# Two transformer blocks on one core: the second block's RMS norms applied behind the weight products

## The chip, the core and the metric

One of the eight cores of a Trainium2 chip runs the whole program as one launch. The metric is device time in microseconds (us), the median of three runs. A profiled execution was taken of the same program; the span from its first to its last instruction is a little shorter than its own device time.

## What is computed

The input is x, 512 tokens by 1024 features, in float32. A first block (attention with compressed, windowed and indexed branches, then a squared-ReLU feed-forward layer of width 4096) is followed by a second one, which is what the change touches:

```
x = x + 0.5 * swiglu(rms_norm(x, norm_ffn1), gate1, up1, down1)
h = rms_norm(x, norm_mix);  p = h @ w_in
q, k, v, rw_in = split(p)              # 512, 512, 512 and 1792 columns
o_sb = stick_breaking_attention(rms_norm per head(q), rms_norm per head(k), v)
o_rw = rwkv7_time_mix(rw_in)           # a recurrence over the tokens
x = x + concat(o_sb, o_rw) @ w_out
x = x + 0.5 * swiglu(rms_norm(x, norm_ffn2), gate2, up2, down2)
rms_norm(x, g) = x * (1 / sqrt(mean(x*x) + 1e-6)) * g
```

The inverse root is one number per token, so it can be taken out of a product with a weight matrix, whose sum runs over the features. The feed-forward width of the second block is 2816, which is 22 tiles of 128.

## The kernel before

Activations lie with features on the 128 partitions and the 512 tokens along the free axis. x is eight such tiles (`x[:, k, :]`). Every float32 product of weights is made of three matmuls on numbers of shorter mantissa (`product`, L342 to L346): high weights by high activations, high by low, low by high. So each weight tile is split into a high half (ScalarE, `split`, L1041, a copy at L1050) and a low half (VectorE, `lo`, L1495, a subtraction at L1502), and each activation tile as well: `hs[:, 0]` is the high half, `hs[:, 1]` the low one. One product tile of 128 output features is 8 feature tiles k by 3 matmuls, 24 in all; a down tile has 11 feature tiles and 33.

Weights come by DMA from the sync queue into a ring of four slots in the order of `weight_stream` (L108), and are split into three double slots (`SPLIT`). `ahead(name, n)` (L1054, L1506), called by ScalarE and VectorE at fixed places of their programs, splits the tile three places behind tile n. Its high half waits for TensorE to have finished tile n (`parts_done`), its low half waits for the high one. The order of work on each engine is written out by hand, and each engine works strictly through its own list; a semaphore wait holds up everything behind it.

A norm of the second block goes as follows. ScalarE squares each x tile (`squares`, L1061), and TensorE sums over the partitions with an all-ones matrix: all eight squares for `g1` (`norm`, L398, matmul at L386), or, for `mix` and `g2`, a sum that GpSimd has added up (`add_squares`, L2106) and the last square (`late_sumsq`, L390, matmuls at L394 and L396). ScalarE takes Ln and Exp (`root`, L1070, at L1066 and L1067) into `rstd`. Then `normalize` (L1523) on VectorE forms x times gain times rstd in `ht` (L1531), ScalarE writes the high half (`norm_high`, L1074, at L1080), VectorE the low half (L1541), for k from 0 to 7, and TensorE follows k by k with the first two product tiles together (`gemms`, L352, with `ready`).

Behind `g1` and `g2` run the gate and up tiles (`swiglu_gemms`, L613): per pair of tiles ScalarE takes Silu of the gate's bank (L1246), VectorE multiplies by the up bank (L1796), ScalarE copies the high half of the hidden tile (L1249) and VectorE makes its low half (L1799). After 11 pairs come eight down tiles, each added to x by VectorE (`add_to_x`, L1803, at L1806), and then the same for the other half.

Behind `mix` come eight tiles of q and k (L644). For each one ScalarE squares the bank (L1264), TensorE sums per head (`head_norm`, L638, at L641), ScalarE takes Ln and Exp with the 1e-6 as bias (L1269), VectorE multiplies into `qk2` (L1823). Four tiles of v follow token-major (`token_gemm`, L364; copied at L1274); it needs banks 0 to 3, which the last `qk2` frees. Then 14 tiles of the recurrence's input `u` (L920), with the attention's twelve steps (`sb_step`) written in between: ScalarE scales the bank into `u` (L1367), VectorE adds the shifted bank (`token_mix`, L1874, at L1877), and TensorE may use the bank again. From the tile with n = 9 on, VectorE also prepares the recurrence (L1891 to L1921), and TensorE turns values (`turn_values`, L731, at L735) as soon as a token mix is done.

Of the kernel before, what the change touches and what calls it, by code (L numbers as in the profile page):

```python
# [135 lines left out]
def build(nc, xt, consts, cols, pos, ada, ada_late, mats, extra, out):  # L136
    ctx = ExitStack()
    with ctx:
# [76 lines left out]
        rstd = tmp[:, 4, :]  # L215

# [30 lines left out]

        def hid_at(part, k):
            return hids[:, part, k, :]
# [18 lines left out]
        unmixed = gates.rearrange("p t c -> p (t c)")[:, 0:14]  # L268
        AT = [area(at * K, (4, T)) for at in (32, 44)]
# [33 lines left out]
        HNORMS = ["pre1", "f1", "g1", "mix", "g2"]  # L303

# [8 lines left out]
        def _(pe):  # L313
# [38 lines left out]
            def gemms(outs, kc, src, ready=None):  # L352

                ws = [take(name, P, full, value) for name, b, full, value in outs]
                for k in range(kc):
                    if ready and ready[1] + k >= 0:
                        pe.wait_ge(S(ready[0]), ready[1] + k + 1)
                    for w, (name, b, full, value) in zip(ws, outs):
                        mm = product(bank[:, b, :], [v[:, k, :] for v in w], [src(part, k) for part in (0, 1)],
                                     k == 0, k == kc - 1)  # L360
                        if k == kc - 1:
                            mm.then_inc(S(full), 1)

# [26 lines left out]
            def late_sumsq(tag):  # L390
# [3 lines left out]
                pe.matmul(bank[:, 4, :], const("ones"), sq[:, 0, :], start=True, stop=False)  # L394
                pe.wait_ge(S("sq"), KD * (NORMS.index(tag) + 1))
                pe.matmul(bank[:, 4, :], const("ones"), sq[:, KD - 1, :], start=False, stop=True).then_inc(S("ms"), 1)  # L396
# [213 lines left out]
            norm("g1")  # L610


            def swiglu_gemms(m, i, tag=None):  # L613

                for half in range(2):
                    for n in range(NG):
                        b = 2 * (n % 2)
                        v = NG * (2 * (int(m) - 1) + half) + n + 1
                        claim(b, "silu", v)
                        claim(b + 1, "gated", v)  # L620
                        if n == 0 and half == 0:
                            gemms([("gate" + m, 0, "gate_full", v), ("up" + m, 1, "gate_up_full", v)], KD, h_at,
                                  ("h", KD * HNORMS.index("g" + m)))
                        else:
                            gemm("gate" + m, b, KD, h_at, "gate_full", v)
                            gemm("up" + m, b + 1, KD, h_at, "gate_up_full", v)
# [5 lines left out]
                if tag:  # L632
                    late_sumsq(tag)

            swiglu_gemms("1", 0, "mix")
# [8 lines left out]
            for n in range(8):  # L644
                claim(n % 4, "qk2", n + 1)
                if n == 1:
                    gemms([("w_in2", i, "qk_full", i + 1) for i in (0, 1)], KD, h_at, ("h", KD * HNORMS.index("mix")))
                elif n > 1:
                    gemm("w_in2", n % 4, KD, h_at, "qk_full", n + 1)
                if n >= 1:  # L650
                    head_norm(n - 1)
# [1657 lines left out]
```

## Time and profile before

| | |
|---|---|
| runs | 1993.13, 1993.29, 1999.71 us; median 1993.29 us |
| the profiled execution | 1992.02 us; its span 1989.9 us |
| TensorE matmuls busy | 1854.4 us, 93% of the span |
| VectorE, ScalarE, GpSimd busy | 874.4, 681.2, 136.6 us |
| mean granted TensorE clock | 0.971 of full speed |
| read from HBM | 168.33 MB, 86 GB/s over the span |

How to read it: a matmul's busy time overlaps its neighbour's, so TensorE's share says that something was in flight and not that the engine ran at its peak. What the other engines do costs time only where TensorE waits for it, or where it is itself the last to finish in a stage. The timeline gives the start and duration of each instruction, and the brackets behind it the idle time of its engine before it and what ended that time. [...]

### The profile page before, as it was taken

What the parts mean: (1) busy time and instruction counts of PE and PEld (TensorE: products, weight loads), DVE (VectorE), ACT (ScalarE), POOL (GpSimd) and SP (SyncE); (2) the same over time, 40 slices, a digit from 0 to 9 for tenths busy, and PEclk for the clock granted to TensorE, in tenths of its full rate; (3) what the DMA queues carried; (4) which work ended last, traced back from release to release, by engine and by line L of the source; (5) the groups of instructions that cost most, each with busy time, mean ns of one, the idle gap of its engine ahead of it and who ended that gap; (6) DMA issues with size and microseconds to landing.
All of it is one profiled execution on the core that took longest, in us unless ns stands there. A gap on an engine that the chain in (4) does not pass through costs nothing. (4 is left out here: it accounts for less than half of the span.)

```text
span 1989.9 us, 27544 instructions
## 1 busy us (share of the span) xinstructions
PE 1854.4 (93%) x11644; PEld 1427.3 (72%) x11644; DVE 874.4 (44%) x1393; ACT 681.2 (34%) x1046; POOL 136.6 (7%) x109
## 2 busy tenths in 40 slices
PE   5899988979999999899999988999789899999999
PEld 2566655758888886688888866665588578888887
DVE  5266776364334344533333343244755543333332
ACT  3225446343223233322122324466322342212221
POOL 0013434200000002000000010000000010000000
PEclk8999999989999999999999999999899899999999
DMA  9672110112222222123123212111000122322230
GB/s 378 214 249 101 33 28 32 54 45 104 95 96 96 95 96 85 53 97 126 64 99 109 99 53 85 53 43 44 21 4 4 54 84 96 115 86 85 96 132 38
DMA packets 44474, 176.13 MB, mean 89 GB/s; under 512 B 5568, under 2 KB 5824, under 8 KB 41024
## 3 DMA queue, kind: packets, MB, share of 16 engines
q1 hardware_dynamic: 44352, 174.38, 24.9%
q8 instruction: 92, 1.51, 0.3%
q14 instruction: 30, 0.25, 0.0%
HBM read 168.33 MB, written 2.10 MB: 86 GB/s over the span
## 5 line engine op out<-in xcount | busy, mean ns | idle before, releaser
L344 PE MATMUL bank<-hs,wsp 128*128 128x512 f32 x1368 | 554.7, 405 | 21.2 <-DVE hs L1541 11.5
L1050 ACT ACTIVATE wsp<-ring 128x1024 fp32r<-128x1024 f32 (+2 forms) x244 | 268.7, 1104 | 842.6 <-PE bank L346 840.6
L345 PE MATMUL bank<-hs,wsp 128*128 128x512 f32 x1368 | 539.7, 395 | 0.0
L346 PE MATMUL bank<-hs,wsp 128*128 128x512 f32 x1368 | 539.4, 394 | 0.0
L1502 DVE TENSOR_TENSOR wsp<-ring,wsp 128x1024 fp32r<-128x1024 f32 (+2 forms) x244 | 312.0, 1281 | 421.8 <-ACT wsp L1050 421.7
L344 PEld LDWEIGHTS bank<-hs,wsp 128*128 128x128 f32 x1368 | 261.0, 191 | 102.9 <-issue 41.2
L345 PEld LDWEIGHTS bank<-hs,wsp 128*128 128x128 f32 x1368 | 261.5, 191 | 55.8 <-issue 3.6
L346 PEld LDWEIGHTS bank<-hs,wsp 128*128 128x128 f32 x1368 | 260.8, 191 | 56.0
L346 PE MATMUL bank<-hids,wsp 128*128 128x512 f32 x608 | 241.3, 397 | 0.0
L345 PE MATMUL bank<-hids,wsp 128*128 128x512 f32 x608 | 241.3, 397 | 0.0
L344 PE MATMUL bank<-hids,wsp 128*128 128x512 f32 x608 | 241.2, 397 | 0.0
L346 PEld LDWEIGHTS bank<-hids,wsp 128*128 128x128 f32 x608 | 114.7, 189 | 27.7
L345 PEld LDWEIGHTS bank<-hids,wsp 128*128 128x128 f32 x608 | 114.7, 189 | 27.7
L344 PEld LDWEIGHTS bank<-hids,wsp 128*128 128x128 f32 x608 | 114.7, 189 | 27.7
L2109 POOL TENSOR_TENSOR arena<-arena 128x512 f32<-128x512 f32 x24 | 43.2, 1802 | 1212.0 <-ACT arena L1062 1212.0
L1806 DVE SCALAR_TENSOR_TENSOR x<-bank,x 128x512 f32<-128x512 f32 x40 | 27.7, 691 | 174.7 <-PE bank L346 174.7
L1796 DVE TENSOR_TENSOR tmp<-tmp,bank 128x512 f32<-128x512 f32 x44 | 30.2, 687 | 128.5 <-PE bank L346 128.5
L1158 ACT ACTIVATE arena<-arena,smin 128x512 f32<-128x512 f32 (+3 forms) x96 | 53.1, 554 | 76.3 <-DVE smin L1669 76.2
L496 PE MATMUL bank<-cst,arena 128*128 128x128 f32 x240 | 40.1, 299 | 26.8 <-ACT arena L1166 10.8
L496 PEld LDWEIGHTS bank<-cst,arena 128*128 128x128 f32 x240 | 27.5, 149 | 44.9 <-ACT tmp L1145 13.0
L406 PE MATMUL bank<-arena,c 128*32 128x512 f32 x176 | 27.1, 697 | 25.1 <-DMA arena<-ada 15.1
L1758 DVE TENSOR_TENSOR arena<-arena,bank 128x512 f32<-128x512 f32 x24 | 16.5, 688 | 73.8 <-PE bank L346 73.8
(313 smaller groups left out, 1800.4 us busy)
## 6 DMA issues: line engine op xcount, KB each, us to landing
ring<-m_gate SPq DMA_DIRECT2D x44, 512.0 KB, 3.4
ring<-m_up SPq DMA_DIRECT2D x44, 512.0 KB, 3.4
ring<-m_down SPq DMA_DIRECT2D x32, 704.0 KB, 4.1
ring<-m_w_in SPq DMA_DIRECT2D x38, 512.0 KB, 3.5
arena<-ada_late SPq DMA_DIRECT2D x16, 1024.0 KB, 5.9
ring<-m_w_up SPq DMA_DIRECT2D x32, 512.0 KB, 3.4
ring<-m_w_down SPq DMA_DIRECT2D x32, 512.0 KB, 3.4
ring<-m_w_out SPq DMA_DIRECT2D x16, 512.0 KB, 3.6
```

The lines of the kernel that those rows point to most:

```text
L344: pe.matmul(out, lhs[0], rhs[0], start=start, stop=False)
L345: pe.matmul(out, lhs[0], rhs[1], start=False, stop=False)
L346: return pe.matmul(out, lhs[1], rhs[0], start=False, stop=stop)
L406: mm = pe.matmul(bank[32 * j:32 * j + 32, 7, :], c32[:, k, :], tile[:, n * T:(n + 1) * T], start=(k == 0), stop=(k == KD - 1), skip_group_ ...
L496: mm = pe.transpose(bank[:, b, (c + k) * P:(c + k + 1) * P], soft[p % 4][:, e, k * P:(k + 1) * P], const("ident"))
L1050: act.activation(wsp[:, s % SPLIT, 0, 0:size], ring[:, i % RING, 0:size], ACT.Copy)\
L1158: act.activation(soft[p % 4][:, e, 0:kv], soft[p % 4][:, e, 0:kv], ACT.Exp, scale=-1.0, bias=smin[:, n:n + 1], accum_out=ssum[:, n:n + 1]) ...
L1502: dve.tensor_tensor(wsp[:, s % SPLIT, 1, 0:size], ring[:, i % RING, 0:size], wsp[:, s % SPLIT, 0, 0:size].bitcast(F32), ALU.subtract).then ...
L1758: ins = dve.tensor_tensor(ybuf[:, nn, :], ybuf[:, nn, :], bank[:, nn % 4, :], ALU.add)
L1796: dve.tensor_tensor(f, f, bank[:, 2 * (nn % 2) + 1, :], ALU.mult).then_inc(S("gated"), 1)
L1806: dve.scalar_tensor_tensor(out=x[:, nn, :], in0=bank[:, nn % 4, :], scalar=scale, in1=x[:, nn, :], op0=ALU.mult, op1=ALU.add).then_inc(S(" ...
L2109: pool.tensor_tensor(sq[:, 0, :], sq[:, 0, :], sq[:, k, :], ALU.add).then_inc(S("sq_sum"), 1)
```

## The change

For all three norms of the second block the split now takes x times gain (`unscaled_high` on ScalarE, an Identity with the gain as scale, and `unscaled_low` on VectorE), without the inverse root, as soon as an x tile is final. TensorE starts the next product without waiting for the root; the summing matmuls stand between or behind the first product tiles. `g1` sums its squares k by k inside the first two tiles (`sums`); for `mix` and `g2` the sum is behind the first tile.

The inverse root is applied to what comes out. For each gate tile, VectorE multiplies the bank by `rstd` into `ftmp` (counted by `scaled`) and Silu reads that; each product of gate and up gets a second multiplication by `rstd`. For q and k the root cancels in the per-head norm but for the 1e-6, which VectorE adds to the bank of the per-head sums as 1e-6 times 64 times the mean square (`unscaled`). For v the root is needed per token on the partitions: TensorE turns `rmix` into four columns (bank 6, behind tile 2 of q and k), VectorE copies them, and ScalarE's copy of v takes them as scale. For each of the 14 u tiles VectorE multiplies the bank in place by `rmix` before ScalarE and the token mix read it. In `swiglu` the order on VectorE changes: the low half of the weights that `ahead("up", n)` asks for now stands ahead of the multiplication by the up bank, and the whole loop waits for the root first.

Two tiles move because x times gain is now written while the tile before is still being read: the recurrence's output goes to `orw`, and half of g2's input to `h2a`; g2's squares go to `sq2`.

```diff
@@ TensorE
-            def gemms(outs, kc, src, ready=None):
+            def gemms(outs, kc, src, ready=None, sums=None):
...
+                    if sums:
+                        sumsq(sums, k)
...
-            norm("g1")
+            def swiglu_gemms(m, i, src):
...
-                        claim(b, "silu", v)
-                        claim(b + 1, "gated", v)
+                        claim(b, "scaled", SCALED["g" + m] + NG * half + n + 1)
+                        claim(b + 1, "gated", 2 * v - 1)
+                        ready = ("h", KD * HNORMS.index("g" + m)) if n == 0 and half == 0 else None
+                        if m == "1" and ready:
+                            gemms([("gate1", 0, "gate_full", v), ("up1", 1, "gate_up_full", v)], KD, src, ready, "g1")
                         else:
+                            gemm("gate" + m, b, KD, src, "gate_full", v, ready)
+                            if ready:
+                                late_sumsq("g2")
+                            gemm("up" + m, b + 1, KD, src, "gate_up_full", v)
...
             for n in range(8):
                 claim(n % 4, "qk2", n + 1)
-                if n == 1:
-                    gemms([("w_in2", i, "qk_full", i + 1) for i in (0, 1)], KD, h_at, ("h", KD * HNORMS.index("mix")))
...
+                gemm("w_in2", n % 4, KD, h_at, "qk_full", n + 1, ("h", KD * HNORMS.index("mix")) if n == 0 else None)
+                if n == 0:
+                    late_sumsq("mix")
+                if n == 2:
+                    pe.wait_ge(S("rms"), NORMS.index("mix") + 1)
+                    claim(6, "scaled", SCALED["mix"] + 9)
+                    for t in range(NT):
+                        mm = pe.matmul(bank[:, 6, t:t + 1], rmix[:, t * P:(t + 1) * P], const("ident")[:, 0:1],
+                                       start=True, stop=True)
+                    mm.then_inc(S("r_turned"), 1)
@@ ScalarE
+            def unscaled_high(k, dst, g):
+                act.activation(dst(0, k), x[:, k, :], ACT.Identity, scale=vec(g, k)).then_inc(S("h_hi"), 1)
...
-                        act.wait_ge(S("gate_full"), v + 1)
...
-                        act.activation(ftmp[:, n % 2, :], bank[:, 2 * (n % 2), :], ACT.Silu).then_inc(S("silu"), 1)
+                        act.wait_ge(S("scaled"), SCALED["g" + m] + NG * half + n + 1)
+                        act.activation(ftmp[:, n % 2, :], ftmp[:, n % 2, :], ACT.Silu).then_inc(S("silu"), 1)
...
-                act.wait_ge(S("qk_ms"), n + 1)
+                act.wait_ge(S("scaled"), SCALED["mix"] + n + 1 + (n > 1))
...
-                act.wait_ge(S("u_full"), n + 1)
+                act.wait_ge(S("scaled"), SCALED["u"] + n + 1)
@@ VectorE
+            def unscaled_low(tag, k, dst, g):
+                dve.wait_ge(S("h_hi"), KD * HNORMS.index(tag) + k + 1)
+                dve.scalar_tensor_tensor(out=dst(1, k), in0=x[:, k, :], scalar=vec(g, k), in1=dst(0, k).bitcast(F32),
+                                         op0=ALU.mult, op1=ALU.subtract).then_inc(S("h"), 1)
...
+                    if tag == "2" and nn:
+                        unscaled_low("g1", nn - 1, h_at, "norm_ffn1_2")
                     own("x_post")
...
             def swiglu(m, i):
+                dve.wait_ge(S("rms"), NORMS.index("g" + m) + 1)
...
+                        dve.wait_ge(S("gate_full"), v)
+                        if v > 2:
+                            dve.wait_ge(S("hid2"), v - 2)
+                        dve.tensor_tensor(f, bank[:, 2 * (nn % 2), :], rstd, ALU.mult).then_inc(S("scaled"), 1)
+                        ahead("up" + m, NG * half + nn)
                         dve.wait_ge(S("silu"), v)
                         dve.wait_ge(S("gate_up_full"), v)
                         dve.tensor_tensor(f, f, bank[:, 2 * (nn % 2) + 1, :], ALU.mult).then_inc(S("gated"), 1)
-                        ahead("up" + m, NG * half + nn)
+                        own("gated")
+                        dve.tensor_tensor(f, f, rstd, ALU.mult).then_inc(S("gated"), 1)
...
+                dve.wait_ge(S("qk_ms"), nn + 1)
+                dve.scalar_tensor_tensor(out=bank[:, 4 + nn % 2, :], in0=unscaled, scalar=EPS * DH,
+                                         in1=bank[:, 4 + nn % 2, :], op0=ALU.mult, op1=ALU.add).then_inc(S("scaled"), 1)
...
+                dve.wait_ge(S("u_full"), n + 1)
+                dve.tensor_tensor(bank[:, n % 2, :], bank[:, n % 2, :], rmix, ALU.mult).then_inc(S("scaled"), 1)
                 ahead("w_in2", 8 + n, ("w_in2", 21))
                 token_mix(n)
```

## Rows read from the trace of the kernel before

**Rows 1.** TensorE waits: waiter, whom it waited for, us in total, times, longest

```profile
PE bank L344 <- DVE hs L1541: 11.5, 3, 3.8
```

**Rows 2.** Timeline, 789 to 821 us: start, duration, engine, line; [idle before it]

```profile
789.41 0.69 DVE L1766 TENSOR_TENSOR arena<-arena,tmp 128x512 f32<-128x512 f32 x1 [1.93 <-ACT tmp L1067]
...
790.92 0.69 DVE L1766 TENSOR_TENSOR arena<-arena,tmp 128x512 f32<-128x512 f32 x1
...
803.36 0.69 ACT L1066 ACTIVATE tmp<-bank,epsc 128x512 f32<-128x512 f32 x1 [1.22 <-PE bank L386]
...
807.15 0.77 PE L344 MATMUL bank<-hs,wsp 128*128 128x512 f32 x1 [3.84 <-DVE hs L1541]
...
814.69 1.28 ACT L1239 ACT_TABLE_LOAD   x1
...
820.72 0.39 PE L344 MATMUL bank<-hs,wsp 128*128 128x512 f32 x1
```

**Rows 3.** By stretch: PE, PEld, DVE, ACT, POOL busy; granted clock; DMA share, GB/s

```profile
807.00:810.00 3.00, 2.85 (x7) 2.30 (x8) 3.00 (x6) 1.26 (x2) 0.00 (x0) 0.50 0.02 5
810.00:813.00 3.00, 3.00 (x10) 2.35 (x9) 3.00 (x6) 1.49 (x3) 0.00 (x0) 0.56 0.00 0
```

**Rows 4.** Timeline of TensorE: four summing products against a constant, two instructions each

```profile
1561.49 3.60 PE L1011 MATMUL bank<-arena,cst 128*128 128x512 f32 x8
```

**Rows 5.** Timeline of TensorE around the mixer's norm

```profile
1172.91 1.02 PE L394 MATMUL bank<-arena,cst 128*128 128x512 f32 x2
...
1194.42 1.13 PE L641 MATMUL bank<-tmp,cst 128*128 128x512 f32 x2 [1.01 <-ACT tmp L1264]
```

**Rows 6.** Timeline around the last norm: weight splits, the squares' sum, a later tile

```profile
1604.56 1.06 ACT L1050 ACTIVATE wsp<-ring 128x1024 fp32r<-128x1024 f32 x1 [3.86 <-PE bank L346]
...
1610.00 1.06 ACT L1050 ACTIVATE wsp<-ring 128x1024 fp32r<-128x1024 f32 x1 [3.86 <-PE bank L346]
...
1615.18 1.02 PE L394 MATMUL bank<-arena,cst 128*128 128x512 f32 x2
...
1634.43 0.39 PE L344 MATMUL bank<-hs,wsp 128*128 128x512 f32 x1
```

**Rows 7.** Groups by line: the column turns of the first block

```profile
L415 PE MATMUL bank<-cst,arena 128*128 128x4 f32 x24 | 3.8, 284 | 1.0 <-ACT arena L1085 1.0
```

**Rows 8.** Timeline, where the first half's down tiles begin

```profile
929.52 0.40 PE L344 MATMUL bank<-hids,wsp 128*128 128x512 f32 x1
...
931.20 1.63 DVE L1502 TENSOR_TENSOR wsp<-ring,wsp 128x1408 fp32r<-128x1408 f32 x1 [0.72 <-ACT wsp L1050]
```

**Rows 9.** Timeline of TensorE at the end of the eight q and k tiles

```profile
1236.68 2.07 PE L641 MATMUL bank<-tmp,cst 128*128 128x512 f32 x2 [3.06 <-ACT tmp L1264]
...
1241.22 0.76 PE L344 MATMUL bank<-wsp,hs 128*128 128x512 f32 x1 [2.48 <-DVE arena L1823]
```

**Rows 10.** Groups by line, VectorE, 1270 to 1398 us: weights' low halves

```profile
L1502 DVE TENSOR_TENSOR wsp<-ring,wsp 128x1024 fp32r<-128x1024 f32 x10 | 12.3, 1225 | 30.7 <-ACT wsp L1050 30.7
```

**Rows 11.** Timeline of the last u tiles: PSUM evictions, token mixes, TensorE's turns

```profile
1402.06 0.69 ACT L1367 ACTIVATE arena<-bank,gates 128x512 f32<-128x512 f32 x1 [3.15 <-PE bank L346]
...
1406.73 0.75 DVE L1877 SCALAR_TENSOR_TENSOR arena<-bank,col,arena 128x511 f32<-128x511 f32 x1
...
1418.85 0.75 DVE L1877 SCALAR_TENSOR_TENSOR arena<-bank,col,arena 128x511 f32<-128x511 f32 x1 [2.00 <-ACT arena L1367]
...
1419.65 0.66 PE L735 MATMUL bank<-cst,arena 128*128 128x128 f32 x4 [1.70 <-DVE arena L1877]
...
1428.54 0.75 DVE L1877 SCALAR_TENSOR_TENSOR arena<-bank,col,arena 128x511 f32<-128x511 f32 x1
...
1429.35 0.66 PE L735 MATMUL bank<-cst,arena 128*128 128x128 f32 x4 [2.02 <-DVE arena L1877]
```

**Rows 12.** Busy time by stretch in the same tail, columns as in Rows 3

```profile
1418.00:1421.00 3.00, 1.35 (x6) 0.69 (x6) 0.75 (x1) 1.34 (x3) 0.00 (x0) 1.00 0.00 0
1428.00:1432.00 4.00, 2.65 (x23) 1.52 (x23) 2.00 (x6) 1.75 (x4) 0.00 (x0) 0.81 0.01 2
```

More of the change, by code:

```diff
@@ L303, in build @@
         HNORMS = ["pre1", "f1", "g1", "mix", "g2"]
+        SCALED = {"g1": 0, "mix": 2 * NG, "u": 2 * NG + 9, "g2": 2 * NG + 23}
         last = {}
@@ L1212, in post @@
                     root("post" + tag)
-            def pre(tag, ready, at, add=None):
-                for k in range(KD):
-                    act.wait_ge(S(ready), at + k + 1)
-                    squares(tag, k, x[:, k, :])
-                root(tag)
-                norm_high(tag, add)
-            post("1", "w_out", 1, 0)
-            pre("f1", "x_post", 0, lambda k: mod[:, 24 + k:25 + k])
+            def unscaled_high(k, dst, g):
+                act.activation(dst(0, k), x[:, k, :], ACT.Identity, scale=vec(g, k)).then_inc(S("h_hi"), 1)
+            post("1", "w_out", 1, 0)
+            for k in range(KD):
+                act.wait_ge(S("x_post"), k + 1)
+                squares("f1", k, x[:, k, :])
+            root("f1")
+            norm_high("f1", lambda k: mod[:, 24 + k:25 + k])
             for q in range(FF1_PARTS):
@@ L1233, in _, with silu @@
                 post("2", "w_down", FF1_PARTS, q)
-            pre("g1", "x_post", KD)
-            def silu(m, i, tag=None):
+            for k in range(KD):
+                act.wait_ge(S("x_post"), KD + k + 1)
+                unscaled_high(k, h_at, "norm_ffn1_2")
+                squares("g1", k, x[:, k, :])
+            root("g1")
+            def silu(m, i):
                 for half in range(2):
@@ L1253, in silu @@
                         ahead("down" + m, 2 * n + half)
-                        if tag and half:
+                        if half and m == "1":
                             act.wait_ge(S("x_added"), KD * (i + half) + n + 1)
-                            squares(tag, n, x[:, n, :])
-            silu("1", 0, "mix")
-            root("mix")
-            norm_high("mix")
+                            unscaled_high(n, h_at, "norm_mix_2")
+                            squares("mix", n, x[:, n, :])
+            silu("1", 0)
+            act.wait_ge(S("ms"), NORMS.index("mix") + 1)
+            do(act.activation(unscaled, bank[:, 4, :], ACT.Identity, scale=1.0 / D, bias=epsc[:, 0:1]))
+            do(act.activation(rmix, unscaled, ACT.Ln))
+            act.activation(rmix, rmix, ACT.Exp, scale=-0.5).then_inc(S("rms"), 1)
+            own("rms")
             for n in range(8):
@@ L1800, in swiglu, with add_to_x @@
                            .then_inc(S("hid2"), 1)
-                    add_to_x(i + half, 0.5, "down" + m, 2, half)
-            def add_to_x(i, scale, name, n_parts, part):
+                    add_to_x(i + half, 0.5, "down" + m, 2, half, ("mix", h_at, "norm_mix_2") if half and m == "1" else None)
+            def add_to_x(i, scale, name, n_parts, part, after=None):
                 for nn in range(KD):
@@ L1807, in add_to_x @@
                                              op0=ALU.mult, op1=ALU.add).then_inc(S("x_added"), 1)
+                    if after and nn == KD - 1:
+                        unscaled_low(after[0], nn, *after[1:])
                     ahead(name, n_parts * nn + part)
+                    if after and nn < KD - 1:
+                        unscaled_low(after[0], nn, *after[1:])
                 dve.wait_ge(S("x_added"), KD * (i + 1))
             swiglu("1", 0)
-            normalize("mix", lambda k: vec("norm_mix_2", k))
             do(dve.tensor_scalar(sbg[:, 0:1], vec("sb_q"), DH ** -0.5, None, ALU.mult))
```

69 lines of the change are left out of this document (38 added, 31 removed).

## The prediction, made before the change was run

> **What bounds the kernel now.** I read the busy times first: TensorE has something in flight nearly all the time and no other engine half of it, so a gain can only come from stretches in which TensorE waits or runs slowly. The list of its waits says where this change can act: three waits, 11.5 us together, for the first low half that `normalize` makes [rows 1]. The timeline at each of the three shows more than the wait. At `g1` the rows to see are the restart at 807.15 and the third product tile's first matmul at 820.72 [rows 2]: 48 matmuls in 13.57 us. At the pace elsewhere, a tile of 24 in 5.44 us (two weight splits one w_out2 tile apart [rows 6]), they take 10.9. The rest is the clock: after the wait it is granted at 0.50, and in the next 3 us at 0.56 [rows 3], so at half speed for 2.6 us of the first stretch's 2.85 busy ones and on to about 812.6. So the unit of the sum is the time from the end of one stage's products to a later tile, not the wait.
>
> **g1.** Now VectorE does two operations per x tile, 1.51 us [rows 2]; `unscaled_low` adds one of the kind that takes 0.75 [rows 11], about 2.25 a tile. The first low half comes behind the second x tile: 789.41 + 1.51 + 1.51 + 0.7 = 793.1. TensorE starts there; per k it has six matmuls (1.36 us) and a summing product of 0.9 (3.60 for four [rows 4]), so 8 x 2.26 = 18.1 us. VectorE's pace is the same to a hundredth; its last low half, behind 789.41 + 1.51 + 6 x 2.25 and the last tile's own 3 us, comes at 807.4, which alone would let TensorE end at 809.7. TensorE binds, since it starts cold. The half clock, 5.5 us as in the rows of before, costs half of that, 2.7. End: 793.1 + 18.1 + 2.7 = 813.9 instead of 820.72, a gain of 6.8. Bounds: no cold start, 9.5; lower, 4.8, if the fourth tile's weights come 2 us late. For these the chain from the sum is Ln, Exp, table load, split, low half: 0.69 + 0.69 + 1.28 [rows 2] + 1.06 [rows 6] + 1.23 [rows 10], with the hops some 5.3 us, under a tile of 5.44. It just holds.
>
> **mix.** TensorE's last down product ends at 1172.91, and head sum 0 starts at 1194.42 [rows 5]. After the change: tile 0 (5.44), the two late summing products (1.8), tile 1 (5.44) = 12.7, ending at 1185.6. x's last tile needs an addition (0.69), a split that is in its way (1.06), the high and the low half (0.69, 0.75), 3.2 us, and tile 0 asks for it after 21 of its matmuls, 4.8 us: covered by 1.6. The gain is 8.8, less the four turns of `rmix`. Their nearest row is 284 ns per instruction with two per turn [rows 7]: 8 x 0.28 = 2.3 busy and at least 1.5 where they overlap; I take 1.8. Net 7.0 (6.5 to 7.3).
>
> **g2.** From 1615.18 to 1634.43 [rows 6], 19.25 us, against the same 12.7: a gain of 6.6 (6.2 to 6.8).
>
> **The tail of q and k.** Per tile a VectorE operation of 0.75 stands between the per-head sum and Ln. For six tiles it has a whole product tile as cover. At the end it has none: TensorE waits 3.06 us for square 7, which stands behind tile 6's Exp, and then 2.48 for the last `qk2` [rows 9]; both chains grow by 0.75. Loss 1.5 (1.3 to 2).
>
> **The 14 u tiles.** The new multiplication (0.69) waits for the same tile as ScalarE's split (1.06 [rows 6]) and stands ahead of the low half that waits for this split. In ten tiles VectorE idles 30.7 us before those low halves, all of it for the split [rows 10], 3 us on average. There the multiplication ends before the split, so neither the low half nor ScalarE's eviction is later: cost 0, hidden by the split; without that cover it would be 0.69 + 0.69 a tile. Cover is missing at the end, where no tile is left to split. Before, ScalarE evicted tile 11 at 1402.06 and VectorE came to its mix only at 1406.73, with no idle time [rows 11]. Now eviction has to follow the multiplication on a VectorE that is late: 0.69 and, in a round trip that VectorE sits out, 0.69 + 0.1, 1.5 us together. Tile 13 is the same (1428.54, no idle). At tile 12 VectorE waits for the product and its eviction (2.00 idle), so only 0.75 is added; tile 10 loses some tenths. TensorE waits for these mixes [rows 11], and the recurrence behind them. Loss 3.8 (2.5 to 6).
>
> **At nothing:** the 88 new multiplications of 0.69 in the swiglu loops. Two product tiles take 10.9 us; VectorE's work per pair becomes 2 x 1.23 + 4 x 0.69 = 5.2. The tight place is the turn to the down tiles: the first starts at 929.52, the low half of its third weight tile runs from 931.20 for 1.63 [rows 8], until 932.8. That comes first now, then product, root, high half, low half (four of 0.7), done at about 935.8. TensorE asks for this hidden tile after 30 matmuls, 929.52 + 7.0 = 936.5. Cover 0.7; if it breaks, the overrun is paid four times. `unscaled_high` and `unscaled_low` for `mix` and `g2` lie beside tiles of 5.44 us or more, in which ScalarE waits 3.86 [rows 6] and VectorE, with 0.69 and 1.23 to do, about as long. No DMA is added or moved; SP's order is unchanged, and its loads still follow the low halves.
>
> **Sum.** 6.8 + 7.0 + 6.6 = 20.4 gained, 1.5 + 3.8 = 5.3 lost: 15.1. The profiled execution took 1992.02 (span 1989.9), so 1976.9; it lies 1.3 below the median of the runs, 1993.29, from which the same sum gives **1978.2**. About 0.5%, 10 us here, is what a measurement of this kernel can tell from no change.
>
> **Rivals.**
>
> *The clock falls in the tail.* Before tile 13 TensorE idled 1.70 us and the clock stayed at 1.00; around the next gap, 2.02 us before 1429.35, it was 0.81 [rows 11, 12]; after 3.84 it is at 0.50 [rows 2, 3]. The two gaps grow by the losses of tiles 12 and 13, to about 2.5 and 3.5 us. If the first already halves the clock, tile 13 and what follows run slow for up to 5.5 us, 2.7 lost, and VectorE's waiting there lets most of it through: 1981. For it: the 0.81. Against: the 1.00, and VectorE's own work hides part. [...] No run here shows the tail with longer gaps yet. Chance 0.2.
>
> *The fast restart outruns its weights.* The fourth tile of `g1` and `g2`, and with it the chain root, table load, split, comes late; and the cover of 0.7 at the down tiles breaks. Two to three microseconds per swiglu, one at each of four turns: 1978.2 + 5 + 4 = 1987. For: 5.3 of 5.44, and 0.7. Against: each row used is a full duration, and `g2` has one more tile of time. Chance 0.1.
>
> *The u tiles pay every time, and the kernel is slower.* Place: VectorE's wait for `u_full` and ScalarE's for `scaled` tie both to one order, and the twelve attention steps stand behind them in both lists. If no multiplication hides, 14 x (0.69 + 0.69 + 0.1) = 20.7, and if each of twelve steps starts 0.69 later, 8.3: 29 instead of 3.8, so 1978.2 + 25.2 = 2003.4. It decides from 18.9 us on (20.4 less 1.5), 1.35 per tile. For: the tail shows the full price. Against: 30.7 us of idle in front of ten of the tiles. Chance 0.06.
>
> *It does little of what it says:* TensorE, interleaving eight sums into `g1` at half speed throughout, gains nothing there: 1985. The half clock would have to last 18 us of unbroken work, and in no row does it. Chance 0.04.
>
> **Numbers.** The forecast has 0.6. It and the clock's rival lie below 1983.3, where faster by 0.5% begins: 0.8. Late weights and a `g1` without gain lie within 0.5%: 0.14. The u tiles' rival lies above: 0.06. Downwards the range takes in the best bounds, `g1` without a cold start (2.7) and the least losses (1.5) with the upper ends of the other two (0.5): 1973.5, and some 2 us for what is not seen. Upwards it takes in the clock and the lower bounds of the gains, `g1` 2.0 and the rest 0.9 less, with the highest losses (2.7): 1983.8 to 1986.5. So 1971 to 1986; left out are the u tiles and half of the late weights.
>
> **What would show it.** Right: no wait of the first product of `mix` and `g2` at all, and a granted clock of 1.00 there; `g1`'s first product near 793 and its third tile near 814; the third wait's place taken by waits for x tiles; q and k to v 1.5 later; token mixes 11 to 13 with an idle time of 0.7 before them, behind ScalarE; 88 more VectorE multiplications and no wait at the down tiles. Wrong: a wait for a low half of weights behind a restart, a wait for hidden tiles at the down tiles, or an attention stage that is longer from 1266 to 1376 by more than a microsecond.

## The result, and the profile after the change

The changed kernel took 1974.07 us (median of four runs: 1969.80, 1971.07, 1977.06, 1978.41), the kernel before 1993.5 (four runs, 1993.13 to 1999.71). The ratio is 0.9914, with a 95% interval from 0.9890 to 0.9938. Forecast were 1978.2 and a range of 1971 to 1986. The profiled execution after took 1969.80 us (span 1968.0).

That lies inside the range, but two things that the reasoning did not have work against each other behind it. Between the two profiled executions the span fell by 21.9 us. Of these, 8.3 had been won before the first changed instruction ran. Of the rest, 13.6, one stage gave 4.4 less than forecast, because of where an operand lies. By its interval the ratio stands for 12 to 22 us, so the runs alone could not tell these 13.6 from the 15.1 of the forecast; the traces do.

**The part that is not the change.** The first block's code is the same in both kernels, yet VectorE's first operation behind the root of the norm that ends the first block's feed-forward ("the root" from here on) starts at 789.41 before [rows 2] and at 781.11 after. Both traces by stretch (columns as in rows 3) show where the attention of the first block ran; before:

```profile
200.00:300.00 100.00, 86.01 (x610) 57.67 (x608) 73.49 (x229) 46.92 (x131) 37.44 (x35) 0.92 0.10 30
300.00:400.00 100.00, 87.32 (x577) 62.25 (x577) 48.42 (x141) 49.66 (x126) 34.74 (x27) 0.96 0.14 48
```

and after:

```profile
200.00:300.00 100.00, 86.53 (x646) 58.06 (x646) 76.78 (x236) 48.89 (x135) 40.97 (x39) 0.97 0.10 30
300.00:400.00 100.00, 87.53 (x555) 62.82 (x554) 47.59 (x133) 49.68 (x121) 32.96 (x25) 0.98 0.16 53
```

The granted clock differs (0.92 and 0.96 against 0.97 and 0.98), and little else does. Followed by VectorE's instructions, which are the same in both, the kernel after is 1.6 us ahead at 200 us, 7.7 at 400 and 8.3 from 442 on: most of the lead arises in these two stretches. That the clock is its cause is inferred from this. In the three later kernels whose first block is also the same instruction for instruction (`qk_plain`, `u_plain`, `u_twice`), this root came at 783.3, 789.6 and 794.8. So the same code differs by up to 13.7 us up to here, one run's whole time says little below that, and from here on stages are measured from that root on.

**The stages.** Each row is the length of a stage before less that after, in us, from the starts of named instructions in the two traces; the last column is the same for a pair in which one placement is mended (`before_arena96` and `after_arena96`, below).

| stage | forecast | before to after | mended pair |
|---|---|---|---|
| g1: root to the last down product of the first swiglu | +6.8 | +6.96 | +6.91 |
| mix: to head sum 0 | +8.8 | +8.85 | +9.00 |
| q and k, with the turns of `rmix`: to the first v product | -3.3 | -2.08 | -2.06 |
| v and u tiles 0 to 9: to token mix 9 | 0 | +0.19 | +0.38 |
| tail: to the recurrence's first masked pairs | -3.8 | -2.96 | -4.37 |
| recurrence: to the first addition of w_out2 | 0 | +1.01 | +2.05 |
| w_out2: to its eighth addition | 0 | -0.63 | -0.01 |
| g2 and its first 22 tiles: to the first down product | +6.6 | +4.45 | +7.80 |
| the rest | 0 | -2.20 | 0.00 |
| sum | +15.1 | +13.6 | +19.7 |

The recurrence's row is not a gain. Its code is the same in every kernel here but for where its output goes, and the same stage took between 141.1 and 147.1 us in the 14 traces, with a granted clock of 0.50 in one to three places of it. The other rows repeat within 1.5 us in kernels that do not differ there. So the sums are good to some 3 us.

**TensorE's waits after** (waiter, whom it waited for, us in total, times, longest):

```profile
PE bank L761 <- DVE arena L1937: 12.7, 3, 6.7
...
PE bank L361 <- DVE hs L1799: 5.3, 1, 5.3
...
PE bank L661 <- ACT tmp L1295: 3.7, 1, 3.7
```

Of the three waits of [rows 1] one is left, with `unscaled_low` (L1799) in it: `g1`'s, which now begins behind the last product of the layer above and ends 3.80 us behind the root. The turns of the tail (L761) rank ahead of it, with 12.7 against 8.9 before (5.14, 1.70 and 2.02).

**g1.** The timeline after; it answers to [rows 2]:

```profile
781.11 0.69 DVE L1805 TENSOR_TENSOR arena<-arena,tmp 128x512 f32<-128x512 f32 x1 [1.93 <-ACT tmp L1092]
...
784.91 0.77 PE L361 MATMUL bank<-hs,wsp 128*128 128x512 f32 x1 [5.29 <-DVE hs L1799]
...
791.10 1.02 PE L407 MATMUL bank<-arena,cst 128*128 128x512 f32 x2
...
793.35 1.02 PE L407 MATMUL bank<-arena,cst 128*128 128x512 f32 x2
...
804.57 1.02 PE L407 MATMUL bank<-arena,cst 128*128 128x512 f32 x2
805.02 0.79 PE L361 MATMUL bank<-hs,wsp 128*128 128x512 f32 x1
...
807.00 1.28 ACT L1268 ACT_TABLE_LOAD   x1
808.30 1.06 ACT L1075 ACTIVATE wsp<-ring 128x1024 fp32r<-128x1024 f32 x1
```

The first product stands 3.80 behind the root (forecast 3.7), a k takes 2.25 us (793.35 less 791.10; forecast 2.26), and the third tile starts at 805.02, 23.91 behind the root against 31.31 before. The weights' chain holds: the split behind the table load starts at 808.30, and no wait for weights follows: the wait for the first product is the only one that the profile lists for TensorE up to the end of the first swiglu.

**mix, and the end of q and k.** TensorE's timeline after; it answers to [rows 5, 9]:

```profile
1157.65 0.39 PE L361 MATMUL bank<-hs,wsp 128*128 128x512 f32 x1
...
1163.11 1.02 PE L415 MATMUL bank<-arena,cst 128*128 128x512 f32 x2
...
1170.31 1.02 PE L661 MATMUL bank<-tmp,cst 128*128 128x512 f32 x2
...
1176.66 0.95 PE L673 MATMUL bank<-cst 128*128 128x1 f32 x8
1177.46 1.10 PE L661 MATMUL bank<-tmp,cst 128*128 128x512 f32 x2
...
1214.00 2.08 PE L661 MATMUL bank<-tmp,cst 128*128 128x512 f32 x2 [3.70 <-ACT tmp L1295]
...
1219.19 0.77 PE L361 MATMUL bank<-wsp,hs 128*128 128x512 f32 x1 [3.12 <-DVE arena L1883]
```

No bracket stands behind 1157.65: the first product waits for nothing, and head sum 0 comes 12.66 later, at a granted clock of 1.00 throughout. The turns (L673) take 0.80 of TensorE's time (1177.46 less 1176.66), and the two waits at the end are 3.70 and 3.12, where [rows 9] has 3.06 and 2.48.

**The u tiles.** VectorE's groups from 1248 to 1376 us, the same ten tiles as in [rows 10]:

```profile
L1535 DVE TENSOR_TENSOR wsp<-ring,wsp 128x1024 fp32r<-128x1024 f32 x10 | 12.2, 1224 | 3.5 <-ACT wsp L1075 3.5
L1989 DVE TENSOR_TENSOR bank<-bank,cst 128x512 f32<-128x512 f32 x11 | 7.7, 699 | 20.0 <-PE bank L363 19.9
```

The 30.7 us of idle time before the low halves are down to 3.5; the new multiplication (L1989) has taken over the wait for the product, and 0.35 a tile is left, which is the split's 1.06 less the multiplication's 0.70. In the tail there is no such cover (VectorE, ScalarE and TensorE after, tiles 11 and 13):

```profile
1384.67 0.70 DVE L1989 TENSOR_TENSOR bank<-bank,cst 128x512 f32<-128x512 f32 x1
1385.46 0.69 ACT L1400 ACTIVATE arena<-bank,gates 128x512 f32<-128x512 f32 x1 [8.20 <-DVE bank L1989]
...
1386.18 0.75 DVE L1937 SCALAR_TENSOR_TENSOR arena<-bank,col,arena 128x511 f32<-128x511 f32 x1 [0.81 <-ACT arena L1400]
...
1398.89 0.66 PE L761 MATMUL bank<-cst,arena 128*128 128x128 f32 x4 [2.43 <-DVE arena L1937]
...
1409.29 0.75 DVE L1937 SCALAR_TENSOR_TENSOR arena<-bank,col,arena 128x511 f32<-128x511 f32 x1 [0.81 <-ACT arena L1400]
...
1410.10 0.66 PE L761 MATMUL bank<-cst,arena 128*128 128x128 f32 x4 [3.52 <-DVE arena L1937]
```

Multiplication, eviction and token mix stand one behind the other: 1386.18 less 1384.67 is the 1.51 that tile 11 pays.

**g2** shows what was missed. Its first product waits for nothing, and the clock stands at 1.00 from 1598 to 1618, as forecast. ScalarE's weight splits along its gate and up tiles, after:

```profile
1614.15 1.06 ACT L1075 ACTIVATE wsp<-ring 128x1024 fp32r<-128x1024 f32 x1 [0.60 <-PE bank L363]
...
1619.69 1.06 ACT L1075 ACTIVATE wsp<-ring 128x1024 fp32r<-128x1024 f32 x1 [1.96 <-PE bank L363]
```

A tile takes 5.54 us, not 5.44 as in [rows 6]. TensorE's groups from 1600 to 1717 us name the reason:

```profile
L361 PE MATMUL bank<-h2a,wsp 128*128 128x512 f32 x84 | 33.5, 399 | 0.0
...
L361 PE MATMUL bank<-hs,wsp 128*128 128x512 f32 x83 | 32.4, 390 | 0.0
```

The products whose activations lie in `h2a`, the change's new place for half of the normed x, take longer in flight than those in `hs`. By the starts of successive matmuls it is 233.5 ns against 227.6; the hidden tiles (`hids`) in the same arena take 234.2, in the kernel before too. Twelve of a tile's 24 matmuls are concerned, and 44 tiles lose 0.1 each: 4.4 us of g2's gain, and 0.6 at w_out2, half of which reads `orw`. (Twelve times the difference of the two averages is 0.07; in these tiles the products on `hs` that stand among those on `h2a` start every 228.0, against 226.7 in the same tiles before, and that gives the rest.)

### The profile page after: what moved, and what is told of

Same layout as the page of the kernel before. It is cut to its first block and busy times, and to the rows that moved or that the text cites. A ratio compares the mean times of both kernels' runs of the same rounds, so it can differ in the third digit from the quotient of the medians.

```text
span 1968.0 us, 27690 instructions
## 1 busy us (share of the span) xinstructions
PE 1841.9 (94%) x11652; PEld 1420.8 (72%) x11652; DVE 935.7 (48%) x1480; ACT 692.1 (35%) x1047; POOL 134.5 (7%) x109
## 5 line engine op out<-in xcount | busy, mean ns | idle before, releaser
L361 PE MATMUL bank<-hs,wsp 128*128 128x512 f32 x1160 | 472.5, 407 | 11.3 <-DVE hs L1799 5.3
L362 PE MATMUL bank<-hs,wsp 128*128 128x512 f32 x1160 | 454.9, 392 | 0.0
L363 PE MATMUL bank<-hs,wsp 128*128 128x512 f32 x1160 | 454.8, 392 | 0.0
L361 PEld LDWEIGHTS bank<-hs,wsp 128*128 128x128 f32 x1160 | 219.6, 189 | 83.1 <-issue 34.9
L362 PEld LDWEIGHTS bank<-hs,wsp 128*128 128x128 f32 x1160 | 219.9, 190 | 50.2 <-issue 6.0
L363 PEld LDWEIGHTS bank<-hs,wsp 128*128 128x128 f32 x1160 | 219.4, 189 | 47.1
L363 PE MATMUL bank<-h2a,wsp 128*128 128x512 f32 x176 | 70.0, 397 | 0.0
L361 PE MATMUL bank<-h2a,wsp 128*128 128x512 f32 x176 | 69.9, 397 | 0.0
L362 PE MATMUL bank<-h2a,wsp 128*128 128x512 f32 x176 | 69.8, 396 | 0.0
L1276 ACT ACTIVATE hids<-tmp 128x512 fp32r<-128x512 f32 x44 | 27.8, 632 | 118.3 <-DVE tmp L1846 118.3
```

Source lines behind the costliest of these rows:

```text
L361: pe.matmul(out, lhs[0], rhs[0], start=start, stop=False)
L362: pe.matmul(out, lhs[0], rhs[1], start=False, stop=False)
L363: return pe.matmul(out, lhs[1], rhs[0], start=False, stop=stop)
L1276: act.activation(hids[:, 0, n, :], ftmp[:, n % 2, :], ACT.Copy).then_inc(S("hid2_hi"), 1)
```

## The experiments

**1. Is it a start at a multiple of 64 bytes?** The arena begins at byte 149408 of a partition, `hs` at 33280. Edits: the changed kernel (`after_arena32`) and the kernel before (`before_arena32`) with

```
+        place[0] += 32
         arena, arena_at = at("arena", [P, 74 * 256])
```

and the changed one with 64 (`after_arena64`).

> The changed kernel with one edit: the large shared buffer (arena, which holds hids, h2a and orw) begins 32 bytes later in SBUF. In the changed kernel it begins at 149408, 32 above a multiple of 64, and hs at 33280, a multiple of 64. In that trace matmuls that read hs follow each other every 227 ns, those that read hids, h2a or orw every 233 to 234. [...] Theory B, the place of the buffer or who writes it decides, not the remainder: all stays, 5.54 and 7.73, 1187 and about 1974.

> Control for the run with 32 bytes: the changed kernel with the arena 64 bytes later, so that it moves twice as far and keeps the remainder of 32. Theory A (the remainder by 64 decides): nothing changes, a gate2 tile 5.54 us, a down tile 7.73, from the second root to the end 1186 to 1188. Theory B in the form that any shift helps (the distance to another buffer decides): a gain as with 32 bytes, down tile 7.48.

> The kernel before with the arena 32 bytes later: what the change is worth when no operand of a product pays for its place. Theory A: only the down tiles of the three feed-forwards (hids) gain, 1824 matmuls x 7.6 ns = 14 us, 8 of them behind the second root: from there to the end 1200.5 becomes about 1192.5, the whole about 1979. The changed kernel, equally shifted, is then faster by 17 to 19 us behind the second root instead of 13.6, since the 4.4 us that the gate and up tiles of g2 lost by half of their operands in h2a, and the 0.6 of the w_out2 tiles, come back. Theory B: no change, 1200.5 and 13.6.

Measured: no gain. From the root to the end `after_arena32` took 1186.4 and `after_arena64` (one run) 1189.1, against 1186.9; `before_arena32` 1198.7 against 1200.5. Ratios to the kernel before: 0.9917 (0.9894 to 0.9941) for the changed kernel with 32 bytes, 0.9990 (0.9973 to 1.0007) for the kernel before with 32. By Theory A, that the remainder by 64 decides, the matmuls on the arena should start every 227 ns with 32 bytes, where it begins at 149440, a multiple of 64, as those on `hs` do. They start every 233.3 ns there, and with the 64 bytes that leave the remainder at 32 as well. Theory A fell.

**2. Is it an address above 131072?** Edits: the same changed kernel with its buffers in another order, arena, hs, wsp, ring, x (`after_low`), and wsp, arena, hs, ring, x (`after_mid`), in front of the rest.

> The 32-byte theory has fallen: with the arena 32 or 64 bytes later the arena's matmuls go at 233.3 ns both times, hs at 227.7. What is left of the theories: C, an address of the moving operand above 131072 bytes costs the 6 ns (hs lies at 33280 to 66048, the weight halves that the v products read as moving operand at 88576 to 122368, both 227; the arena lies at 149408 to 225184). D, the arena's own content or its writers cost it. This run gives the changed kernel another order of buffers in SBUF and nothing else: arena (16896 to 92672), hs, wsp, ring, x, then the rest as before. By C hids, h2a and hs all go at 227, a down tile takes 7.49 us instead of 7.73, a gate2 tile 5.45 instead of 5.54; from the second root to the end about 11 less than 1186.5 (1680 matmuls x 6.5 ns), so 1175.5, and the whole some 16 less, about 1958 give or take 5. Weight loads from wsp, now partly above 131072, hide under 227 ns with their 189. By D all stays: 233.3, 1186.5, 1974.

> The changed kernel with the buffers in the order wsp (16896), arena (50688 to 126464), hs (126464 to 159232), ring, x, the rest: so hs, not the arena, lies across 131072. By theory C (above 131072 costs 6 ns) hids and h2a go at 227 and hs at 233, and inside one product tile the first two k of the high half (below 131072) are faster than the other six: where the pace steps gives the boundary. By D (the arena's content or writers) hids stays at 233 and hs at 227. By a third, E (an operand above wsp in address is slow, or one that conflicts with it), hids, h2a and hs are all at 233.

Measured: `after_low` took 1957.28 us, 0.9841 of the kernel before (0.9824 to 0.9859), with 1170.8 from the root to the end. `after_mid`, one run, took 1949.85, with 1169.8. TensorE's groups in `after_low` over the whole span:

```profile
L361 PE MATMUL bank<-hids,wsp 128*128 128x512 f32 x608 | 236.5, 389 | 0.0
...
L361 PE MATMUL bank<-h2a,wsp 128*128 128x512 f32 x176 | 68.9, 391 | 0.0
```

and in `after_mid` from 976 to 1091 us, where `hs` lies above 131072:

```profile
L361 PE MATMUL bank<-hs,wsp 128*128 128x512 f32 x169 | 65.7, 389 | 0.0
```

These are at 389 to 391, or 226.7 to 227 ns from start to start, `hs` above 131072 too and without a step inside the tile. So the gain that C forecast for `after_low` came, and C was wrong: `after_mid` refutes it. What both orders have in common is that each of these buffers begins at a multiple of 512.

**3. A larger power of two?** Edits: the arena 96 bytes later in the changed kernel and in the one before, and 224 bytes later in the changed one. What lies behind the arena moves along; nothing else changes.

> Theory C (above 131072) has fallen too: with hs at 126464 to 159232 its matmuls still took 227 ns. In both new orders every buffer began at a multiple of 512 bytes; in the kernels with 233 to 234 ns the arena began at 149408, 149440 and 149472, of which none is a multiple of 128. Theory F: the moving operand's start counts, not by 64 but by a larger power of two, 128 to 512. This is the changed kernel with the arena 96 bytes later, at 149504 = 292 x 512, and nothing else. By F hids, h2a and orw go at 227, from the second root to the end about 1172 (1186.4 less 14), the whole about 1959, give or take 5. Theory G, the order of the buffers (arena behind hs and wsp, far from both) costs it: 233.3, 1186.5 and 1974 as with 32 and 64 bytes.

> The changed kernel with the arena 224 bytes later, at 149632: a multiple of 128 and not of 256. If F holds, this tells its block: 227 ns for hids, h2a and orw if multiples of 128 are enough, 233 if it takes 256 or more. By G 233.

> The kernel before with the arena 96 bytes later, at a multiple of 512: what the change is worth when no operand pays for its place. By F hids goes at 227; from the second root to the end 1200.5 falls by some 8 for the 1056 matmuls of the down tiles and a few more for the recurrence and the first sums, to about 1189, the whole to about 1978. The changed kernel with the same shift is then faster by 17 to 18 us behind the root: the 13.6 seen, and the 5 that half of the operands in h2a and orw cost it. By G no change.

Measured: VectorE's additions of down tiles in `after_arena96`,

```profile
1729.38 0.69 DVE L1857 SCALAR_TENSOR_TENSOR x<-bank,x 128x512 f32<-128x512 f32 x1 [4.38 <-PE bank L364]
...
1736.86 0.69 DVE L1857 SCALAR_TENSOR_TENSOR x<-bank,x 128x512 f32<-128x512 f32 x1 [4.38 <-PE bank L364]
```

and in `after_arena224`:

```profile
1741.46 0.69 DVE L1857 SCALAR_TENSOR_TENSOR x<-bank,x 128x512 f32<-128x512 f32 x1 [4.60 <-PE bank L364]
...
1749.16 0.69 DVE L1857 SCALAR_TENSOR_TENSOR x<-bank,x 128x512 f32<-128x512 f32 x1 [4.60 <-PE bank L364]
```

A down tile takes 7.48 us with the arena at a multiple of 512, and 7.70 at a multiple of 128 only (7.73 in the changed kernel). The changed kernel with 96 bytes took 1958.37 us, 0.9824 (0.9800 to 0.9848); the kernel before with 96 bytes 1974.84, 0.9914 (0.9884 to 0.9944), which is as much as the whole change brought. The two mended kernels are 16.5 us apart, and 19.7 behind the root (1190.5 and 1170.8), where 17 to 18 were expected; 2.05 of the 19.7 are the recurrence's. Their stages are the last column of the table: g2's 4.45 - 2.20 becomes 7.80, and w_out2's loss is gone. F holds, G fell.

**4. What does the multiplication of u cost?** Edits: `u_plain` leaves it out, and ScalarE waits for the product itself; `u_twice` does it twice. VectorE's lines of the first:

```
...
-                dve.wait_ge(S("u_full"), n + 1)
-                dve.tensor_tensor(bank[:, n % 2, :], bank[:, n % 2, :], rmix, ALU.mult).then_inc(S("scaled"), 1)
```

> The changed kernel without VectorE's multiplication of the 14 u tiles by rmix (this part of the computation is left out); ScalarE waits for the product itself again. My theory: in ten tiles the multiplication was hidden by ScalarE's weight split, and only the tail paid. So mix 0 to mix 9 stays at 111.7 us, mix 9 to the first masked pairs of the recurrence falls from 47.7 to 44.7, as in the kernel before, and the whole gains 3. Rival: every tile pays 0.5 or more somewhere, with the traces' equal lengths a coincidence of clock and placement: then mix 0 to mix 9 falls by 4 us or more and the whole gains 7 or more.

> The changed kernel with VectorE's multiplication of the u tiles done twice (the output is rmix squared on u; this changes that part of the computation). My theory of the first ten tiles: the multiplication (0.69) hides behind ScalarE's weight split (1.06), which starts with it. Two of them take 1.4 us, some 0.4 us longer than the split with its hops, so the low half and ScalarE's eviction come 0.4 to 0.7 later per tile; from mix 0 to mix 9 at most 111.7 + 10 x 0.7 = 118.7 if that reaches TensorE. If TensorE's own work (it is busy through most of this stage) is the limit there, it stays at 111.7 to 112.5: then the cover is wider than the split that I named. In the tail, mixes 11, 12 and 13 pay 0.69 more each, 2.1 together, so mix 9 to the recurrence's first masked pairs grows from 47.7 to 49.8. Rival (every tile pays): mix 0 to 9 grows by 7 or more.

Measured in `u_plain`, token mixes and who waited for them:

```profile
L1937 DVE SCALAR_TENSOR_TENSOR arena<-bank,col,arena x14: 742/744/751, 1266.1 to 1414.8; 128x511 f32<-128x511 f32 x14
...
  PE bank L761: 8.8, 3
```

Mix 0 to mix 9 took 111.7 us as before, mix 9 to the first masked pairs 44.5 instead of 47.7, and TensorE's waits for the turns are 8.8 again: the multiplication cost 3.2, all of it in the tail. From the root to the end this one run took 1183.1 against 1186.9; its whole time, 1974.51 against the 1969.80 of the profiled run, does not show the gain, since its root came 8.5 us later. The rival (every tile pays) fell. In `u_twice` the first ten tiles took 112.05, 0.3 more in all. So their cover is wider than the split that I named. Its tail took 51.6, 3.9 more, and not 2.1; by stretch:

```profile
1398.00:1408.00 10.00, 4.93 (x25) 3.12 (x26) 6.59 (x13) 3.51 (x6) 0.00 (x0) 0.50 0.00 1
```

The clock stood at 0.50 for these 10 us, of which the changed kernel has some 7 (below). That is a part of the excess; the rest I have not separated.

**5. What does the operation for epsilon cost?** Edit (`qk_plain`): it is left out, and ScalarE waits for `qk_ms`. VectorE's lines of it:

```
...
-                dve.scalar_tensor_tensor(out=bank[:, 4 + nn % 2, :], in0=unscaled, scalar=EPS * DH,
-                                         in1=bank[:, 4 + nn % 2, :], op0=ALU.mult, op1=ALU.add).then_inc(S("scaled"), 1)
```

> The changed kernel without VectorE's operation between the per-head sum and Ln of q and k (the epsilon is left out of the 8 roots, ScalarE waits for the sum itself). From head sum 0 to the first v product the changed kernel took 48.9 us, the kernel before 46.8. My theory: of the 2.1 the four turns of rmix are 0.95 and the two chains at the end 0.65 + 0.64 less some overlap; so here it falls to 47.7, the turns alone staying. Rival: the operation also costs in the six inner tiles, then it falls below 47; or the turns' place in TensorE's order is what costs, then it stays above 48.4.

Measured, TensorE's waits in it:

```profile
PE bank L661 <- ACT tmp L1295: 3.0, 1, 3.0
...
PE bank L361 <- DVE arena L1880: 2.4, 1, 2.4
```

Both are back to about [rows 9] (2.97 and 2.38, against 3.06 and 2.48). Head sum 0 to the first v product took 47.26 instead of 48.88: 1.6 for the operation. Head sum 0 to head sum 6 took 38.97 with it and without it, so the inner tiles pay nothing; all of it is at the end.

**6. Can the tail be mended, and are 256 bytes enough?** Edits (`early352`): the arena 352 bytes later, and the multiplications of tiles 10, 11 and 13 earlier in VectorE's list (`scale_u(n)` is the wait for tile n and its multiplication; lines from it):

```
+        place[0] += 352
...
+                if between:
+                    scale_u(between)
                 dve.tensor_tensor(av[:, c, :], k1, av[:, c, :], ALU.mult)
...
-                    keys(0)
+                    keys(0, 10)
                 if n == 10:
                     decayed(0)
+                    scale_u(11)
                     scan(1)
...
-                    keys(3)
+                    keys(3, 13)
```

> Two edits in stages apart from each other, on the changed kernel. First, the arena begins 352 bytes later, at 149760: a multiple of 256 and not of 512. If a multiple of 256 is enough, hids, h2a and orw go at 227 ns, from the second root to the end about 1169 to 1171, the whole about 1957; if it takes 512, they go at 233, 1184 and 1974. Second, in VectorE's order the multiplications of u tiles 10, 11 and 13 stand some operations earlier, so that ScalarE evicts those tiles while VectorE still works on keys and decays. My theory of the tail: tiles 11 and 13 each paid VectorE's own 0.69 and a round trip to ScalarE that VectorE sat out, 0.8; only the round trips go, 1.5 to 1.7 together, so mix 9 to the first masked pairs takes 46.1 instead of 47.7. Rival: ScalarE or the products are late in any case, and the wait only moves to the next operation: 47.7 stays.

Measured: 1954.91 us, 0.9821 (0.9796 to 0.9846); `hids` and `h2a` start every 226.7 ns, so a multiple of 256 is enough, and from the root to the end it took 1170.6. One of TensorE's groups in it, over the whole span:

```profile
L362 PE MATMUL bank<-hids,wsp 128*128 128x512 f32 x608 | 236.5, 389 | 0.0
```

It is as fast as `after_arena96` within the interval; both beat the kernel before and the changed one. The tail took 47.1 instead of 47.7, where 46.1 was expected: the waits went as I expected, and most of the gain did not come. VectorE's timeline shows the wait for ScalarE gone before mix 11 (1380.92 follows the last of the keys at once):

```profile
1380.72 0.17 DVE L1968 TENSOR_SCALAR arena<-arena 128x8 f32<-128x8 f32 x1
1380.92 0.75 DVE L1938 SCALAR_TENSOR_TENSOR arena<-bank,col,arena 128x511 f32<-128x511 f32 x1
...
1391.87 0.70 DVE L1957 TENSOR_TENSOR bank<-bank,cst 128x512 f32<-128x512 f32 x1 [0.84 <-PE bank L364]
```

Mix 11 comes 0.92 earlier behind mix 10, and mix 13 0.73 earlier behind mix 12, than with 96 bytes alone. But mix 12 then follows mix 11 by 12.47 us instead of 11.89, since its product is late (0.84 idle), and the recurrence follows mix 13 by 7.96 instead of 7.51. The stretches of `early352`

```profile
1381.00:1387.00 6.00, 5.28 (x26) 3.37 (x27) 3.48 (x7) 2.33 (x4) 0.00 (x0) 0.51 0.00 0
```

and of `after_arena96`

```profile
1387.00:1390.00 3.00, 3.00 (x18) 1.50 (x20) 0.94 (x3) 2.15 (x4) 0.00 (x0) 0.50 0.00 0
1390.00:1397.00 7.00, 6.15 (x36) 4.72 (x28) 6.53 (x11) 0.18 (x1) 0.00 (x0) 0.96 0.00 1
```

say why: TensorE goes back to work at about 1381.7 in the one and at 1386.7 in the other, and the clock stays at half until about 1387 and 1390.6. The shorter wait leaves 5.2 us of work at half speed where the longer left 3.9. Part of what the shorter wait saves is so lost again behind it. The end at the recurrence I put down to the same (the clock is at 0.52 from 1404 to 1411 there, and was at 0.63 from 1410 to 1414 with 96 bytes). It is one execution of each, so how often it falls this way is open.

## Why the prediction was right, and where not

- **g1, +6.8:** right, +6.96, by its own steps: first product at +3.80, 2.25 per k, and one cold start. VectorE's period was mis-sized without effect: 2.05 (in the timeline the first multiplications start at 788.78, 790.84 and 792.89), not 2.25: the low half ahead of the first of these starts at 788.12 and takes 0.75, so the next starts 0.09 before it has ended. The clock was at 0.50 from 786 to 789 and back at 1.00 from 792, much as taken. One reading behind the 5.5 us is put wrongly: [rows 3] have 0.50 for all of the first stretch's 2.85 busy us, and the 2.6 belong to the second, at 0.56; their sum stands.
- **mix, +7.0:** the 8.8 was right (+8.85). The term mis-sized is "8 x 0.28 = 2.3 busy ... I take 1.8": the turns took 0.80. The row that I took them from has turns of another form, at a stage with waits between them.
- **q and k, 1.5:** right. The two waits grew by 0.64 each, 1.28, where 0.75 each was taken; taking the operation out gave back 1.6.
- **u tiles 0 to 9, nothing:** right, shown by `u_plain`; `u_twice` shows that the named cover, the split, is not even the limit there. TensorE's own work is the likely one (in flight for 108.3 of the 111.7 us).
- **the tail, 3.8 (2.5 to 6):** 2.96, and 3.2 by `u_plain`. Tiles 11 and 13 paid 1.5 each, as worked out. For tile 12 the forecast added 0.75, and mix 12 follows mix 11 sooner by 0.2: the wait before TensorE's restart at 1386.99 was longer (6.74 against 5.14) and took up more of the time at half clock, so less work fell into it (3.9 us against 5.9). That the loss came out below 3.8 is therefore luck of the clock, not a better price. In the mended pair, where the kernel before happened to have a shorter time at half clock there (3.4 us against 6.8, of which 2.8 lie behind the restart), the tail costs 4.37.
- **the clock's rival:** it did not come true. TensorE's gap before tile 13 grew from 1.70 to 2.43 (L761 at 1398.89), and tile 13 ran at 1.00:

```profile
1384.00:1387.00 3.00, 0.01 (x1) 0.01 (x1) 2.08 (x4) 1.17 (x2) 0.00 (x0) 0.51 0.00 0
1387.00:1391.00 4.00, 4.00 (x23) 2.38 (x24) 1.61 (x5) 2.33 (x4) 0.00 (x0) 0.51 0.00 0
...
1402.00:1410.00 8.00, 4.58 (x21) 3.44 (x19) 6.98 (x11) 0.69 (x1) 0.00 (x0) 1.00 0.00 0
1410.00:1414.00 4.00, 3.90 (x24) 1.92 (x24) 2.00 (x6) 1.63 (x3) 0.00 (x0) 0.67 0.00 0
```

  The 6.74 before the turn at 1386.99 and the 3.52 before 1410.10 came with the half clock. The length of a wait alone does not tell which it will be: in the kernel before 2.02 us were followed by 0.81 [rows 12], and here 2.43 by 1.00. What decides it, these runs do not show.
- **swiglu's multiplications, nothing:** right. No wait for hidden tiles appears: in all down tiles together TensorE has 0.0 us of idle time before the products on `hids` (after the change, whole span):

```profile
L361 PE MATMUL bank<-hids,wsp 128*128 128x512 f32 x608 | 241.1, 397 | 0.0
```

- **g2, +6.6:** the step that failed. The norm's part itself held: with the placement mended the stage takes 121.25, 6.60 less than the 127.85 of the kernel before, as forecast. (The mended pair has +7.80, because `before_arena96` took 129.04 there: its clock was at 0.50 for 6.8 us against 3.4.) But the sum took "a tile of 24 in 5.44 us" for all tiles after the change as before. Half of each tile's operands had moved to `h2a`, whose place costs 0.1 us a tile, and 44 tiles cost 4.4, which left 2.25. I had treated `h2_at` and `mixed_at` as names only. The trace of before had the hint: its down tiles, in the same arena, take 7.73 us for 33 matmuls, or 234 ns, where the others take 227; the forecast itself reckons 7.0 us for 30 of them.
- **The whole:** 13.6 behind the root instead of 15.1, which from 1993.29 alone would give 1979.7. The measured 1974.07 lies below both that and the forecast. In the profiled pair the difference is won in the first block, which no part of the change touches and which ran at a higher clock; the other runs have no trace. The forecast allowed nothing for that, so how far below its middle the measured time lies is luck.

## What to carry to other kernels

When a change moves an operand, cost every instruction that reads it at its new place: compare the start-to-start times of the same instruction on different buffers in the trace that you have, since here three per cent (234 against 227 ns) on half of the matmuls of 44 tiles cost 4.4 us, more than the wait of 3.8 that the change removed in the same stage. Place what TensorE streams in products like these at multiples of 256 bytes in the partition (226.7 ns in `early352`); here one line of padding was worth as much as the whole rewrite of three norms (0.9914 each), and both add up (0.9824). And measure a change from the last point at which the two kernels are still the same.

## What was not expected of the hardware

A product's matmul (512 columns, halves stored as fp32r) started every 226.7 to 227 ns when its moving operand's buffer began at a multiple of 256 bytes (512 in `after_arena96`, 256 in `early352`, and `hs` wherever it lay, in tiles that read nothing else). It started every 233.3 ns at starts that were multiples of only 128 (149632), 64 (149440) or 32 (149472), and at 149408 every 234.2 on `hids` and 233.5 on `h2a`. All tiles in these buffers are 2048 bytes apart, so each has its buffer's remainder. Why 256, what sets 149408 apart from 149472, and whether the stationary operand's start counts was not tried.
